# First expert products with the token block stationary and 512 columns moving, value gathers from dot product 72, and three dense tiles asked for earlier

**Profiler page.** The page is one execution under the profiler, slowest core; times in us unless marked ns, Lnnn a source line. Parts: engine busy times, 40 slices in busy tenths (PEclk is TensorE's granted clock), DMA queues, the critical chain, the costliest instruction groups (busy, mean ns, idle before and its releaser), DMA issues.

```text
span 1717.5 us, 18722 instructions
## 1 busy us (share of the span) xinstructions
PE 1334.3 (78%) x6900; PEld 937.9 (55%) x6900; DVE 1195.2 (70%) x2071; ACT 191.7 (11%) x401; POOL 878.8 (51%) x603
## 2 busy tenths in 40 slices
PE   6878997999999999974347676667776667777766
PEld 4437786887888888861013343434443434445532
DVE  7869898876599999997768788864453444434442
ACT  2013664002111111120000000000000000000000
POOL 3401232332244544546678888875555556455652
PEclk8999998999999999996767676788998889889988
DMA  9998887899798889969899999999999999999997
GB/s 380 421 420 312 319 328 296 363 422 364 301 367 344 305 347 386 351 261 393 327 378 372 367 402 386 393 377 407 389 416 403 408 385 408 404 379 405 404 368 307
DMA packets 108084, 633.90 MB, mean 369 GB/s; under 512 B 29130, under 2 KB 29386, under 8 KB 32458
## 3 DMA queue, kind: packets, MB, share of 16 engines
q0 software_dynamic: 73728, 397.69, 58.5%
q1 hardware_dynamic: 34272, 235.09, 34.3%
HBM read 769.84 MB, written 2.10 MB: 449 GB/s over the span
## 4 chain that ended last, share of the span: by engine, by line
DMA 29%; PE 25%; DVE 17%; POOL 15%; issue 13%; ACT 1%; POOLq 0%; DVEq 0%; SPq 0%; ACTq 0%
DMA ada_ring<-in_peer_u,lru_sq 21%; PE ps L830 13%; PE ps L626 9%; DVE ada_ring L1257 6%; DMA ada_ring<-in_w_ada 5%; POOL ada_ring L567 5%; DVE ada_ring L1623 3%; POOL w_ring L589 3%; POOL hT L589 2%; POOL mixedT L589 2%; POOL keys_sb L589 2%; DMA ada_ring<-in_peer_v,sqsum 1%; POOL mixer L589 1%; DMA w_ring<-in_w_chunks 1%; PE ps L798 0%
## 5 line engine op out<-in xcount | busy, mean ns | idle before, releaser
L567 POOL DMA_INDIRECT ada_ring<-in_peer_u,lru_sq x230 | 385.0, 1674 | 362.6 <-DVE picks L1623 286.0
L1623 DVE CUSTOM_DVE_ANT_0 ada_ring<-ada_ring,first 128x2048 f32<-128x2048 f32 x128 | 290.1, 2290 | 308.1 <-DMA ada_ring<-in_peer_u,lru_sq 308.1
L927 PE MATMUL ps<-keys_sb,mixer 128*32 128x512 f32 x248 | 158.7, 801 | 158.7 <-DMA w_ring<-in_peer_v,sqsum 158.7
L1623 DVE CUSTOM_DVE_ANT_0 ada_ring<-ada_ring,silu_row 128x2048 f32<-128x2048 f32 x102 | 230.2, 2288 | 62.7 <-DMA ada_ring<-in_peer_u,lru_sq 62.7
L927 PE MATMUL ps<-hT,mixer 128*32 128x512 f32 x496 | 158.8, 799 | 145.3 <-DMA mixedT<-in_peer_v,sqsum 145.3
L1257 DVE CUSTOM_DVE_ANT_0 ada_ring<-ada_ring,silu_row 128x2048 f32<-128x2048 f32 x96 | 226.4, 2369 | 31.6 <-DMA ada_ring<-in_w_ada 30.6
L895 PE MATMUL ps<-mixer,w_ring 128*128 128x256 f32 x1024 | 229.4, 382 | 5.8 <-DVE x2T L1663 5.8
L895 PEld LDWEIGHTS ps<-mixer,w_ring 128*128 128x128 f32 x1024 | 192.0, 190 | 50.4 <-issue 18.0
L626 PE MATMUL ps<-hT,w_ring 128*128 128x256 f32 x960 | 214.8, 384 | 3.2 <-DMA w_ring<-in_w_chunks 2.4
L626 PEld LDWEIGHTS ps<-hT,w_ring 128*128 128x128 f32 x960 | 183.1, 193 | 30.2 <-DMA w_ring<-in_w_chunks 2.8
L927 PEld LDWEIGHTS ps<-hT,mixer 128*32 128x32 f32 x496 | 39.6, 141 | 244.6 <-issue 244.6
(11 more groups left out here) (262 smaller groups left out, 1697.8 us busy)
## 6 DMA issues: line engine op xcount, KB each, us to landing
ada_ring<-in_w_ada SPq DMA_DIRECT2D x96, 1024.0 KB, 9.0
w_ring<-in_dense SPq DMA_DIRECT2D x55, 1024.0 KB, 8.9
w_ring<-in_w_chunks SPq DMA_DIRECT2D x48, 1024.0 KB, 9.4
w_ring<-in_w_qkv SPq DMA_DIRECT2D x16, 640.0 KB, 11.1
mixer<-in_dense SPq DMA_DIRECT2D x9, 1024.0 KB, 9.1
ada_ring<-in_peer_u,lru_sq POOLq DMA_INDIRECT x230, 12.7
x2T<-in_xT SPq DMA_DIRECT2D x1, 2048.0 KB, 8.1
first<-in_gates SPq DMA_DIRECT2D x1, 1024.0 KB, 14.2
```

What stands on the lines that cost most here:

```text
L567: g.indirect_dma_start(u_rows[u_slot(n)], None, peer_u, bass.IndirectOffsetOnAxis(ap=u_idx[:, n:n + 1], axis=0), bounds_check=NKEY * NKEY ...
L927: last = mm(bank[ACC_BANKS[q]][g_ * GROUP:(g_ + 1) * GROUP, :], value_w[w % 2][:, at_:at_ + GROUP], v_rows[quad_set(k) * 4 + g_][:, q * 51 ...
L1623: v.tensor_tensor_reduce(u_rows[slot], u_rows[slot], h_token[t], 1.0, 0.0, ALU.mult, ALU.add, dots[t][:, m:m + 1]).then_inc(s_u_used, 1)
```

**Old kernel.**

| | before |
|---|---|
| median of 3 runs | 1730.35 us |
| profiled execution, its own time | 1719.41 us |
| profiled execution, span | 1717.5 us |
| TensorE matmul busy | 1334.3 us (78%) |
| VectorE busy | 1195.2 us (70%) |
| ScalarE busy | 191.7 us (11%) |
| GpSimd busy | 878.8 us (51%) |
| moved by DMA | 633.90 MB, mean 369 GB/s |
| of it gathers (software queue) | 397.69 MB |
| granted TensorE clock, mean | 0.883 |

**Computes.**

```python
q = (tf @ w_q).reshape(T, PEER_HEADS, 2, PEER_HALF)
s = jnp.einsum('thpd,hpnd->thpn', q, sub_keys)
sv, si = lax.top_k(s, PEER_TOPK)                   # 16 of 128, twice per head
...
top_s, pos = lax.top_k(cand_s, PEER_TOPK)          # 16 experts per token and head
idx = jnp.take_along_axis(cand_i, pos, axis=-1)
g = jax.nn.softmax(top_s, axis=-1)
u = u_tab[ic]
act = jax.nn.gelu(jnp.einsum('cd,chkd->chk', xc, u))
w = gc * act
out = jnp.einsum('chk,chkd->cd', w, v_tab[ic])
```

**Modification.** The 32 up tiles are laid out anew: a tile now holds a quarter of the contraction for four expert blocks. The stationary operand becomes a 128x128 piece of hT (tokens), and 512 expert columns move, so that the result has tokens as partitions; it goes through gelu to the arena in that form, four banks are used instead of two, and 64 transposes on TensorE with 16 copies on ScalarE turn the blocks back during the quads 0 to 7. `EARLY` goes from 80 to 72, `TAIL_QUAD` from 58 to 60; the numbers of the quads at which other work is placed are raised by three, so that this work stays near the same dot product. The down pairs go at five per two quads, from quad 29, instead of two per quad from quad 26. The SyncE queue asks for up tiles 0, 2 and 1 behind the query chunks 0, 1 and 3, and for tile 3 behind chunk 6 as before.

```diff
-EARLY = 5 * TOPK
-TAIL_QUAD = 58
+EARLY = 72
+TAIL_QUAD = 60
...
+def downs_of(k):
+    a, b = (max(0, min(2 * DENSE, (m - DOWN_QUAD) * 5 // 2)) for m in (k, k + 1))
+    return range(a, b)
...
+UP_BANKS = ((4, 5), (0, 1))
+TURNS = DENSE // 2
...
-MAP_QUADS = (6, 16)
-GATE_QUAD = 9
-GAIN_QUAD = 25
-DOWN_QUAD = 26
+MAP_QUADS = (9, 19)
+GATE_QUAD = 12
+GAIN_QUAD = 28
+DOWN_QUAD = 29
...
+TILE_CHUNKS = {0: 0, 1: 2, 3: 1, PREFETCH_CHUNK: 3}
...
-INDEX_OUT = {54 + 12 * w: w for w in range(HEADS)}
-INDEX_IN = {66 + 12 * w: w for w in range(HEADS)}
+INDEX_OUT = {46 + 12 * w: w for w in range(HEADS)}
+INDEX_IN = {58 + 12 * w: w for w in range(HEADS)}
...
-                if n == PREFETCH_CHUNK:
+                if n == 0:
+                    sp.wait_ge(s_mix, KC)
+                elif n == 3:
+                    sp.wait_ge(s_x2add, WSLOTS + KC)
+                elif n == PREFETCH_CHUNK:
                     sp.wait_ge(s_h2scaled, KC)
-                    for m in range(4):
-                        sp.dma_start(d_rows[d_slot(m)], dense[m]).then_inc(s_d[d_slot(m)], 16)
+                if n in TILE_CHUNKS:
+                    m = TILE_CHUNKS[n]
+                    sp.dma_start(d_rows[d_slot(m)], dense[m]).then_inc(s_d[d_slot(m)], 16)
...
             def up(n):
-                if n >= 2:
-                    pe.wait_ge(s_upgelu, n - 1)
+                g_, part_ = divmod(n, 4)
+                if part_ == 0 and g_ == 1:
+                    pe.wait_ge(s_htok, 4)
+                if part_ == 0 and g_ >= 2:
+                    pe.wait_ge(s_upgelu, TT * (g_ - 1))
                 pe.wait_ge(s_d[d_slot(n)], 16 * turn(d_slot, n))
-                for k in range(KC):
-                    last = mm(bank[DENSE_BANKS[n % 2]][:, 0:TOK], d_rows[d_slot(n)][:, k * P:(k + 1) * P], hT[:, k, :],
-                              start=(k == 0), stop=(k == KC - 1))
+                for i in range(4):
+                    k = 4 * part_ + i
+                    for t in range(TT):
+                        last = mm(bank[UP_BANKS[g_ % 2][t]][:, :], hT[:, k, t * P:(t + 1) * P],
+                                  d_rows[d_slot(n)][:, i * 512:(i + 1) * 512], start=(k == 0), stop=(k == KC - 1))
                 last.then_inc(s_d_used, 1)
+
+            def turn_rows(j):
+                if j < 2:
+                    pe.wait_ge(s_secondout, 3 + j)
+                else:
+                    pe.wait_ge(s_turned, j - 1)
+                for b in range(2):
+                    for t in range(TT):
+                        last = nc.tensor.transpose(bank[DENSE_BANKS[j % 2]][:, (b * TT + t) * P:(b * TT + t + 1) * P],
+                                                   arena[:, 2 * j + b, t * P:(t + 1) * P], ident[:, :])
+                last.then_inc(s_turnps, 1)
...
+                if k < TURNS // 2:
+                    for j in (0, 1):
+                        turn_rows(2 * k + j)
...
-                if 0 <= k - DOWN_QUAD < DENSE:
-                    for n in (0, 1):
-                        down_pair(2 * (k - DOWN_QUAD) + n)
+                for n in downs_of(k):
+                    down_pair(n)
```

More of the change, by code:

```diff
@@ L157 @@
 DENSE_BANKS = (4, 5)
+UP_BANKS = ((4, 5), (0, 1))
+TURNS = DENSE // 2
 SPARE_BANK, SMALL_BANK, MAP_BANK = 6, 7, 4
-INDEX_UP = {19: 0, 26: 1}
-WEIGHT_UP = 29
-MAP_QUADS = (6, 16)
-GATE_QUAD = 9
-GAIN_QUAD = 25
-DOWN_QUAD = 26
+INDEX_UP = {18: 0, 25: 1}
+WEIGHT_UP = 28
+MAP_QUADS = (9, 19)
+GATE_QUAD = 12
+GAIN_QUAD = 28
+DOWN_QUAD = 29
 X2_QUAD = 60
 PREFETCH_CHUNK = 6
+TILE_CHUNKS = {0: 0, 1: 2, 3: 1, PREFETCH_CHUNK: 3}
 UNITS = 6
@@ L170 @@
 SELECT_DOTS = {7 * w - 5: w for w in range(1, HEADS)}
-UP_EXP = {1: 4, 5: 5, 9: 6, 13: 7, 18: 8, 22: 9, 27: 10, 31: 11}
-UP_GELU = {3: 0, 11: 1, 20: 2, 28: 3}
+UP_EXP = {2: 4, 7: 5, 11: 6, 15: 7, 20: 8, 24: 9, 29: 10}
+UP_GELU = {4: 0, 9: 1, 18: 2, 28: 3}
 HOT_DOTS = tuple(106 + 3 * b for b in range(GB))
 LAST_JOIN_DOT = 155
-DOWN_DOTS = tuple(quad_after(DOWN_QUAD + 8 * j + 7) + 4 for j in range(3))
-INDEX_OUT = {54 + 12 * w: w for w in range(HEADS)}
-INDEX_IN = {66 + 12 * w: w for w in range(HEADS)}
+DOWN_DOTS = (184, 202, 223)
+INDEX_OUT = {46 + 12 * w: w for w in range(HEADS)}
+INDEX_IN = {58 + 12 * w: w for w in range(HEADS)}
 NORM_DOTS = {max(8 * w - 2, w + 1): w for w in range(HEADS)}
-WEIGHTS_OUT = {max(18 + 16 * w, 68 + 12 * w): w for w in range(HEADS - 1)}
-WEIGHTS_IN = {max(21 + 16 * w, 78 + 12 * w): w for w in range(HEADS - 1)}
+WEIGHTS_OUT = {max(18 + 16 * w, 60 + 12 * w): w for w in range(HEADS - 1)}
+WEIGHTS_IN = {max(21 + 16 * w, 70 + 12 * w): w for w in range(HEADS - 1)}
 def build(nc, xT, cols, rowv, pos, w_ada, w_qkv, w_chunks, gates, keys, dense, peer_u, peer_v, out):
@@ L233, in build @@
         d_rows = [mixer[:, DENSE * TOK:DENSE * TOK + D]] + [w_ring[:, i, :] for i in range(4)] \
-            + [mixer[:, i * D:(i + 1) * D] for i in (0, 1, 3)]
+            + [mixer[:, i:i + D] for i in (0, D, 5648)]
         EXTRA = DENSE * TOK + D
@@ L398, in build @@
         s_upgelu = sem("s_upgelu")
+        s_turnps, s_turned = sem("s_turnps"), sem("s_turned")
         s_gates, s_mapps, s_mapin, s_hot, s_gps2, s_join = (
@@ L839, in expert_map @@
                 else:
-                    pe.wait_ge(s_secondout, 4)
+                    pe.wait_ge(s_turned, TURNS)
                 for i, src in enumerate((chosen[t], gates_tok[t])):
@@ L847, in gate_batch @@
                 if b == 0:
-                    pe.wait_ge(s_upgelu, DENSE)
+                    pe.wait_ge(s_turned, TURNS)
                 if b >= 2:
@@ L861, in second_h @@
                 if q < 2:
-                    pe.wait_ge(s_upgelu, DENSE)
+                    pe.wait_ge(s_upgelu, TT * DENSE // 4)
                 else:
@@ L963, in _ @@
                     row_weight((k + 3) // 4)
-                if k in (50, 54):
+                if k in (50, 55):
                     row_weight((k + 2) // 4)
-                if k == TAIL_QUAD:
+                if k == 4 * HEADS - 5:
                     row_weight(HEADS - 1)
@@ L1158, in dots_gelu, with up, turn_rows @@
                 fn(v, v, ACT.Gelu_apprx_tanh).then_inc(s_gelu, 1)
-            def up(n):
-                act.wait_ge(s_d_used, n + 1)
-                fn(arena[:, n, :], bank[DENSE_BANKS[n % 2]][:, 0:TOK], ACT.Gelu_apprx_tanh).then_inc(s_upgelu, 1)
+            def up(g_):
+                act.wait_ge(s_d_used, 4 * (g_ + 1))
+                for t in range(TT):
+                    fn(arena[:, 4 * g_:4 * g_ + 4, t * P:(t + 1) * P],
+                       bank[UP_BANKS[g_ % 2][t]][:, :].rearrange("p (b n) -> p b n", b=4), ACT.Gelu_apprx_tanh
+                       ).then_inc(s_upgelu, 1)
+            def turn_rows(j):
+                act.wait_ge(s_turnps, j + 1)
+                fn(arena[:, 2 * j:2 * j + 2, :], bank[DENSE_BANKS[j % 2]][:, :].rearrange("p (b n) -> p b n", b=2),
+                   ACT.Copy).then_inc(s_turned, 1)
             def second_h(q):
@@ L1203, in _ @@
             for n in range(DENSE):
-                up(n)
+                if n % 4 == 3:
+                    up(n // 4)
                 if n in UP_EXP:
@@ L1210, in _ @@
                 second_h(q)
[L1211 to L1218, removed]
+            for k in range(QUADS):
+                for n in range(quad_after(k - 1) if k else EARLY - 2, quad_after(k) if k < QUADS - 1 else GATHERS + 1):
+                    if n - 2 in SELECT_DOTS and SELECT_DOTS[n - 2] > 10:
+                        gate_exp(SELECT_DOTS[n - 2])
+                    if n % TOPK == 0 and 4 * TOPK < n <= GATHERS:
+                        dots_gelu(n // TOPK - 1)
+                if k < TURNS // 2:
+                    for j in (0, 1):
+                        turn_rows(2 * k + j)
+                if k == QUADS // 2 - 1:
+                    for q in range(4):
+                        acc_out(q)
+                if k == GAIN_QUAD:
                     for q in range(4):
                         gain_rows(q)
[L1221 to L1224, removed]
             for q in range(4):
@@ L1770 @@
         "dense": np.concatenate([
-            a["peer_u"][0][0:DENSE * NKEY].reshape(DENSE, NKEY, KC, P).transpose(0, 3, 2, 1).reshape(DENSE, P, D),
+            a["peer_u"][0][0:DENSE * NKEY].reshape(DENSE // 4, 4 * NKEY, 4, 4, P).transpose(0, 2, 4, 3, 1).reshape(DENSE, P, D),
             a["peer_v"][0][0:DENSE * NKEY].reshape(DENSE // 4, 4, NKEY, 4, 512).transpose(3, 0, 2, 1, 4
```

**After the run.** New time over old: 1.0639, so slower.

The changed kernel takes 1838.3 us (median of 4 runs, 1833.12 to 1843.93) against 1729.94 us before (four runs, one more than in the table of before): ratio 1.0639, 95% interval 1.0616 to 1.0662. It is slower by 6.4%, where 0.9% was forecast.

The account below looks back on a forecast made before the run. The prediction took TensorE to bound the kernel up to 760 us and DMA after. From 1730 us, 15 for moved gathers, less 1.5 for the up products, plus 2 at the end, gave 1745 us, range 1731 to 1755.

Parts of the forecast that it names:

- the cost for which it was forecast: Behind the up products: seven to eight gathers move into the stretch that DMA bounds, 14 to 16 us more; slower 0.82.
- That 512 moving columns bring almost nothing, and that turning the blocks costs nothing.: Up products: about 220 us instead of 221, giving back 1 to 2 us; 64 transposes lie where TensorE is half idle.
- That asking for three tiles earlier changes nothing, as VectorE paces the early gathers.: Early gathers: 3 MB moved forward frees a few us of DMA time, but VectorE, not DMA, paces these gathers.
- That seven to eight gathers would be paid at 397 GB/s, 14 to 16 us.: Gathers at 0.78 MB each, 5.4 to 6.2 MB, leave a stretch with DMA room for the one it bounds.
- That the rest of the kernel stays bound by transfers.: From 760 us on the DMA engines set the pace, busy 0.95, then 0.99 and 0.79 of the time.
- That fewer quads behind the last dot cost 1 to 3 us.: At the end: two quads instead of four leave less transfer to cover the way from weights to last quad.
- The way to the other side, earlier quads and denser down pairs filling idle DMA time.: Rival from 760 us on: filling idle DMA time outweighs the moved gathers, about 1722 us; chance of faster 0.10.

**Why the prediction was wrong.**

Slower was right, and the cost for which it was forecast is there; but it is the smaller part. The size was wrong by a factor of seven (15 us forecast, 108 us measured), and most of the loss came by a way that the prediction did not have.

**The main cause.** GpSimd issues two kinds of gathers: first-table rows, each gather followed by a dot product on VectorE, and quads, four gathers of second-table rows that TensorE adds up, one quad every three dot products. The change starts the quads eight dot products sooner. TensorE's side work (gate products, down products, folds of weights) is placed by quad, and VectorE's side of the same work by dot product. With the start moved by eight dots and the other numbers by amounts that do not match it, each engine reached several hand-overs before the other and stood still; then the gathers, issued in one order by GpSimd, stopped too. TensorE's longest such wait, 29.6 us in the down products, left the DMA engines busy 0.01 of the time from 1360 to 1370 us. Undoing the schedule alone, with the new products, their turning and the early tiles left in, took 1726.7 us against 1726.6 us before (ratio 0.9997); the whole new schedule with the old products took 1839.9 us, as slow as the full change. The parts, undone one after the other:

| part of the schedule | how it was measured | costs |
|---|---|---|
| five down pairs per two quads, their results taken by VectorE too late for that | back to two per quad, with takings that fit: 1838.3 to 1799.9 us | 38 us |
| VectorE's one-hot pairs and joins one dot too soon for TensorE's gate products | one dot later: to 1768.9 us | 31 us |
| quads of the last heads ahead of their weights, which come from those heads' own dot products | quads and folds eight dots later: to 1753.0 us | 16 us |
| seven gathers held back behind the up products | held back in the kernel before: 1751.3 against 1727.1 us | 24 us |

They sum to 109 us. The first three are what undoing brought, 85 us in all. The fourth was measured apart, and stands for the 23 us by which the kernel with the three undone (1753.0 us) is still slower than the one before (1730.5 us on that chip). Between the two profiled executions (1749.8 and 1717.5 us) that kernel has lost 6.8 MB of transfers before 760 us, 17 us at 397 GB/s, and 6.6 MB from 1000 to 1660 us, for which the cause stays open. Two of the times are single runs on another chip than the last two; on each chip the kernel before took 1726.6 to 1730.5 us, so a step is known to some 5 us.

**Step by step.**

- *That 512 moving columns bring almost nothing, and that turning the blocks costs nothing.* Held: the products take 221 us instead of 222, and the kernel with the new products, the turning and the early tiles under the old schedule has the time of before. From the records, 221 us for 32 x 16 x 256 = 131072 columns is 1.68 ns per column, or 4.0 cycles of 2.4 GHz; the granted clock was 1.00 there. At either width the time goes by the columns, and their number did not change. The Trainium skill ("FP8 and Floating Point Precision", section on TensorE precision notes) says that true FP32 takes four passes through the array; the trace agrees.
- *That asking for three tiles earlier changes nothing, as VectorE paces the early gathers.* Held: it was in the kernel of ratio 0.9997. The dots 0 to 70 took 270 us before and after, and VectorE was busy 0.96 of the time from 700 to 720 us.
- *That seven to eight gathers would be paid at 397 GB/s, 14 to 16 us.* The mechanism was right. With seven gathers held back in the kernel before, 6.2 MB went missing before 760 us, which is 16 us at 397 GB/s. The whole of that run took 24 us more, but it also has eleven first-table gathers in a row behind the first quad, and from 760 to 820 us it moved 300 instead of 375 GB/s, 4.5 MB or 11 us at 397 GB/s; the changed kernel, with a quad after every three, moved 360 there. That this row of gathers, and not the hold, costs the rest is read from the traces and was not isolated. So the term may be some us too small, and it is not what made the forecast fail.
- *That the rest of the kernel stays bound by transfers.* This is the step that failed: hand-overs between TensorE and VectorE had no term in the sum, and no reason was given for that. The prediction read a DMA share of 0.99 from 1000 to 1660 us before the change and priced that stretch in bytes. The share was a result of hand-overs that fitted, and the change moved them. It fell to 0.91 and 0.89, and 85 of the 108 us came back when the hand-overs were put right. The numbers stand in the two kernels: the first quarter of the down products ended at quad 33 before, asked for behind gather 179, was taken at dot 183, and TensorE needed it taken only after the next quad. Now it ends at quad 35, behind gather 177, is taken at dot 184, and TensorE needs it at once: three dots and a quad (another three dots) less room, at 5.7 us per dot (dots 184 to 228, before) 34 us. The trace shows a wait of 29.6 us there. The gate products moved by one dot and the one-hot pairs by none; that one dot cost 31 us over the 16 batches, some 2 us in each.
- *That fewer quads behind the last dot cost 1 to 3 us.* From dot 255 to the end it was 50 us before and 33 us after, that is 17 us less; two quads less are left there, 6.2 MB or 16 us at 397 GB/s. So the end got shorter by what its bytes say, and a cost on top of that is not seen.
- *The way to the other side, earlier quads and denser down pairs filling idle DMA time.* It was the reverse: with the takings as placed, the down pairs were the largest single loss.

For such a kernel the Trainium skill ("Perfetto Trace Analysis", section on optimization strategy) advises to find the gaps of the engine that should be busy and the semaphore that ends them. The gap of the DMA engines at 1360 us (share 0.01) leads in two steps, from GpSimd over TensorE's quad to VectorE's taking of the down results, to the cause.

**What to carry to other kernels.**

Where one engine's side work is placed by one count and its partner's by another, list for each hand-over the distance between the two before and after a change of either; a start moved by eight needs every partner moved by eight, and where the partner cannot move, as with weights that come from the last dot products, the start must not. A stretch that is 0.99 busy on DMA is bound by transfers only as long as these distances hold, and here the slack was about one quad: TensorE stopped at 1331.6 us, and GpSimd, with one ordered queue and two sets of buffers for the quads, was done issuing at 1350.9 us, 19 us or some three dots later. An experiment that puts back one side of a hand-over can swap one wait for another of the same size: with the late quads moved and VectorE's folds for them left, the kernel stayed at 1769 us, 65.0 us of TensorE's waits having become 70.6 us of VectorE's. Look at the waits of both engines before concluding that a wait was free.

**What was not expected of the hardware.**

- A dot product's time in the late stretch is set by the rows (5.7 us per dot from dot 184 to 228 before the change, against 2.3 us of VectorE work). By that a hand-over missed by one dot could cost up to 5.7 us each time, as an estimate; the one measured, in the 16 gate batches, cost some 2 us each.
- The DMA engines empty fast: 1349 us was GpSimd's last issue before its wait, and from 1360 to 1370 us they moved 2 GB/s. So the gathers in flight covered some 10 us of the stopped queue, and not the 21.5 us that it stood.
